# The down product of a PEER layer: 384 of 512 tokens dense, the picked rows of V gathered for the other 128

**Trace summary.** One profiled execution on the slowest core, in us unless ns is written; L12 is line 12 of the kernel. 1 busy time (PEld: TensorE's weight loads), 2 busy tenths in 40 slices (PEclk: granted clock), 3 DMA queues, 4 the chain that ended last, 5 costly groups with the idle time before them and its releaser, 6 DMA issues. The chain is left out here.

```text
span 2740.0 us, 33755 instructions
## 1 busy us (share of the span) xinstructions
PE 2574.8 (94%) x11958; PEld 2083.8 (76%) x11958; DVE 1442.7 (53%) x2579; ACT 782.9 (29%) x1138; POOL 326.0 (12%) x243
## 2 busy tenths in 40 slices
PE   6969888999999999999799999999996998899999
PEld 5747667888888888888688888888883776588877
DVE  3476537897655555555255555555556654433322
ACT  2244422223333333333211111111113243333311
POOL 5149502354000000000000000000000030000000
PEclk8989888999999999999899999999998899899999
DMA  6223212244454454454565556566651100232222
GB/s 222 70 77 109 89 65 70 97 144 139 156 178 164 162 183 176 149 184 176 185 190 185 184 184 188 189 188 191 187 167 71 43 32 24 69 100 93 97 92 87
DMA packets 169124, 366.72 MB, mean 134 GB/s; under 512 B 10848, under 2 KB 77280, under 8 KB 166624
## 3 DMA queue, kind: packets, MB, share of 16 engines
q1 hardware_dynamic: 166752, 332.30, 37.2%
q0 software_dynamic: 2304, 33.56, 2.9%
HBM read 296.61 MB, written 69.21 MB: 134 GB/s over the span
## 5 line engine op out<-in xcount | busy, mean ns | idle before, releaser
L1147 DVE TENSOR_TENSOR p_lo<-p_raw,p_hi 128x1024 fp32r<-128x1024 f32 x230 | 281.6, 1225 | 643.8 <-ACT p_hi L1076 329.0
L58 PE MATMUL ps<-p_h_hi,p_hi 128*128 128x512 f32 x1152 | 464.3, 403 | 11.7 <-DVE p_h_lo L197 10.9
L59 PE MATMUL ps<-p_h_lo,p_hi 128*128 128x512 f32 x1152 | 450.9, 391 | 0.0
L60 PE MATMUL ps<-p_h_hi,p_lo 128*128 128x512 f32 x1152 | 450.5, 391 | 0.0
L58 PE MATMUL ps<-p_w_hi,p_hi 128*128 128x512 f32 x1024 | 406.0, 396 | 15.6 <-DVE p_w_lo L1281 15.6
L59 PE MATMUL ps<-p_w_lo,p_hi 128*128 128x512 f32 x1024 | 405.8, 396 | 0.0
L60 PE MATMUL ps<-p_w_hi,p_lo 128*128 128x512 f32 x1024 | 405.6, 396 | 0.0
L1076 ACT ACTIVATE p_hi<-p_raw 128x1024 fp32r<-128x1024 f32 x126 | 133.6, 1060 | 589.0 <-PE ps L60 589.0
L1058 ACT ACTIVATE p_hi<-p_raw 128x1024 fp32r<-128x1024 f32 x144 | 152.3, 1058 | 399.4 <-PE ps L60 399.4
L58 PEld LDWEIGHTS ps<-p_h_hi,p_hi 128*128 128x128 f32 x1152 | 217.8, 189 | 58.2 <-issue 10.2
L60 PEld LDWEIGHTS ps<-p_h_hi,p_lo 128*128 128x128 f32 x1152 | 217.3, 189 | 45.8
(11 more groups left out here) (320 smaller groups left out, 3726.1 us busy)
## 6 DMA issues: line engine op xcount, KB each, us to landing
p_raw<-U_d SPq DMA_DIRECT2D x128, 512.0 KB, 3.6
p_raw<-V_d SPq DMA_DIRECT2D x128, 512.0 KB, 3.6
activations<-p_q SPq DMA_DIRECT2D x128, 256.0 KB, 2.1
gates<-p_dense POOLq DMA_DIRECT2D x16, 2048.0 KB, 9.4
p_big<-gates SPq DMA_DIRECT2D x32, 1024.0 KB, 7.7
p_big<-activations SPq DMA_DIRECT2D x32, 1024.0 KB, 9.9
a_w_raw<-w_ada_d SPq DMA_DIRECT2D x48, 512.0 KB, 3.6
f_raw<-w_gu_d SPq DMA_DIRECT2D x44, 512.0 KB, 3.5
```

The costliest lines, as they stand in the source:

```text
L58: pe.matmul(out, w_hi, x_hi, start=start, stop=False)
L59: pe.matmul(out, w_hi, x_lo, start=False, stop=False)
L60: return pe.matmul(out, w_lo, x_hi, start=False, stop=stop)
L1147: dve.tensor_tensor(lo[:, r % 2, :], raw[:, r, :], hi[:, r % 2, :].bitcast(F32), ALU.subtract).then_inc(lo_ready, 1)
```

**Starting point.**

| | us |
|---|---|
| median of 3 runs | 2744.23 (2730.9 to 2744.83) |
| profiled execution | 2741.7 |
| its span, first to last instruction | 2740.0 |
| TensorE busy in the span | 2574.8 (94%) |
| VectorE busy | 1442.7 (53%) |
| ScalarE busy | 782.9 (29%) |
| GpSimd busy | 326.0 (12%) |

**Reference program.**

```python
u = expert_u[idx]
act = gelu(einsum('cd,chkd->chk', xb, u))
w = g * act
return einsum('chk,chkd->cd', w, expert_v[idx])
```

**Change tried.** The 512 tokens are divided: 384 (`DTOK`) stay in the dense down product, and the last 128 are done by their picks. The up product is left as it is, for all 512 tokens. In detail:

- Gates are built for 384 tokens: 6 laps of 12 tiles in place of 8; the last 28 tiles of the up product have no gates beside them.
- The dense down product's moving operand is 384 columns wide. Groups hold 8 tiles instead of 4. The second group buffer is put over `h_hi` and `h_lo`, so SyncE waits for the end of the up product before group 1.
- The copy to `w_hi` moves from VectorE to ScalarE (`weights_hi`). VectorE forms the product of tile v+1 right after `w_lo` of tile v.
- For the 128 tokens, now one on each partition, VectorE computes two index tables of 128 entries per token: `v_row`, the row of V, and `a_cell`, the place of the token's activation in DRAM. For each of the 128 picks GpSimd issues two indirect DMAs: `fetch_row` brings one row of V (4 KB) to each partition, in one of 8 buffers laid over `dense`, and `fetch_cell` brings one 4-byte activation to each partition. VectorE multiplies the cells with the gates, 16 picks at a time, and adds row times weight to `y_tok`, one instruction of 1024 elements for each pick (`slot`). The slots are put behind tiles 8 to 125 (`SLOT_TILE`), about one to a tile.
- At the end TensorE waits for all 128 slots and transposes `y_tok` into columns 384 to 512 of the eight banks. `summed_y`, for which VectorE's additions wait, is now raised by these transposes and no longer by the last tile's matmuls.

```diff
-    FIRST, MIDDLE, LAST = 28, 96, 4
+    FIRST, MIDDLE, LAST = 28, 72, 28
+    DTOK = DT * P
+    PICKED = NH * TOPK
-    LAPS, PER_LAP = 8, MIDDLE // 8
+    LAPS, PER_LAP = 6, MIDDLE // 6
-    GT = 4
+    GT = 8
+    AHEAD = 8
+    SLOT_TILE = [8 + s * 118 // PICKED for s in range(PICKED)]
+    FETCH = 16
...
                 group(0, 0, True)
+                sp.wait_ge(projected, BLOCKS)
                 group(1, 1, True)
...
+                def fetch_row(s):
+                    if s >= AHEAD:
+                        pool.wait_ge(slot_done, s - AHEAD + 1)
+                    pool.indirect_dma_start(rows[:, s % AHEAD, :], None, v_rows,
+                                            bass.IndirectOffsetOnAxis(ap=v_row[:, s:s + 1], axis=0)).then_inc(row_in[s % AHEAD], 16)
+                def fetch_cell(s):
+                    pool.indirect_dma_start(slot_w[:, s:s + 1], None, a_cells,
+                                            bass.IndirectOffsetOnAxis(ap=a_cell[:, s:s + 1], axis=0)).then_inc(cell_in[s // FETCH], 16)
+                pool.wait_ge(named, 2)
+                for b in range(2):
+                    pool.wait_ge(g_stored[b], 16 * (SUBS // 2))
+                for s in range(AHEAD):
+                    fetch_row(s)
+                for b in range(2):
+                    pool.wait_ge(a_stored[b], 16 * (TILES // 2))
+                for s in range(2 * FETCH):
+                    fetch_cell(s)
+                for s in range(AHEAD, PICKED):
+                    fetch_row(s)
+                    if s - AHEAD + 2 * FETCH < PICKED:
+                        fetch_cell(s - AHEAD + 2 * FETCH)
...
-                        mm = three_pass(pe, ps[:, m, :], hi[:, r % 2, s], lo[:, r % 2, s], w_hi[:, r % 2, :], w_lo[:, r % 2, :], start, stop)
-                        if stop:
-                            mm.then_inc(summed_y, 1)
+                        mm = three_pass(pe, ps[:, m, 0:DTOK], hi[:, r % 2, s], lo[:, r % 2, s], w_hi[:, r % 2, :], w_lo[:, r % 2, :], start, stop)
+                    if stop:
+                        pe.wait_ge(slot_done, PICKED)
+                        for m in ORDER:
+                            pe.transpose(ps[:, m, DTOK:TOK], y_tok[:, m * P:m * P + P], ident[:]).then_inc(summed_y, 1)
...
+                def weights_hi(v, r, first=False):
+                    act.wait_ge(full_done, v + 1)
+                    if not first:
+                        act.wait_ge(mixed, v - 1)
+                    act.activation(w_hi[:, r % 2, :], full[:, r % 2, 0:DTOK], ACT.Copy).then_inc(w_hi_done, 1)
...
+                def slot(s):
+                    if s % FETCH == 0:
+                        k = s // FETCH
+                        a = slice(s, s + FETCH)
+                        dve.wait_ge(cell_in[k], 16 * FETCH)
+                        dve.tensor_tensor(slot_w[:, a], slot_w[:, a], g_of[:, a], ALU.mult).then_inc(slot_ready, 1)
+                        dve.wait_ge(slot_ready, k + 1)
+                    dve.wait_ge(row_in[s % AHEAD], 16 * (s // AHEAD + 1))
...
+                        ins = dve.scalar_tensor_tensor(out=y_tok[:], in0=rows[:, s % AHEAD, :], scalar=slot_w[:, s:s + 1], in1=y_tok[:],
+                                                       op0=ALU.mult, op1=ALU.add)
+                    ins.then_inc(slot_done, 1)
+
+                weigh(0)
+                for v in range(TILES):
+                    rest_of(V0 + v, v % 4)
+                    weights_lo(v)
+                    if v + 1 < TILES:
+                        weigh(v + 1)
+                    for s in range(PICKED):
+                        if SLOT_TILE[s] == v:
+                            slot(s)
```

More of the change, by code:

```diff
@@ L861, in peer @@
         iota, names = sb("iota", [P, TOPK]), sb("names", [P, NKEYS])
-        choice = [sb(n, [P, TOK]) for n in ("choice_i", "choice_j", "choice_g")]
+        choice = [sb(n, [P, DTOK]) for n in ("choice_i", "choice_j", "choice_g")]
         dense = sb("dense", [P, 2, NKEYS, SUB])
-        w_hi, w_lo = sb("w_hi", [P, 2, TOK], F32R), sb("w_lo", [P, 2, TOK], F32R)
+        rows = dense[:].rearrange("p b j c -> p (b j c)").rearrange("p (r d) -> p r d", d=D)
+        w_hi, w_lo = sb("w_hi", [P, 2, DTOK], F32R), sb("w_lo", [P, 2, DTOK], F32R)
+        lane = sb("lane", [P, 1])
+        v_row, a_cell = sb("v_row", [P, PICKED], U32), sb("a_cell", [P, PICKED], U32)
+        slot_w = sb("slot_w", [P, PICKED])
         landed = [sem(f"landed{r}") for r in range(4)]
@@ L873, in peer @@
         HOT_FREE, BANK_FREE = 4, 4
+        named, row_in = sem("named"), [sem(f"row_in{r}") for r in range(AHEAD)]
+        cell_in = [sem(f"cell_in{g}") for g in range(PICKED // FETCH)]
+        slot_ready, slot_done = sem("slot_ready"), sem("slot_done")
         g_in, a_in = [sem("g_in0"), sem("g_in1")], [sem("a_in0"), sem("a_in1")]
@@ L937, in _ @@
                         group(2 * i + gp, gp)
-                        for r in range(4):
-                            v_load(8 * i + (GT * gp + r), r)
+                        for t in range(GT):
+                            v_load(2 * GT * i + (GT * gp + t), t % 4)
             @block.gpsimd
@@ L1026, in _ @@
                 for x in range(3):
-                    for t in range(TT):
+                    for t in range(DT):
                         mm = pe.transpose(ps[:, 4 + x, t * P:t * P + P], tok[:, x, t, :], ident[:])
@@ L1041, in _ @@
                     tile(U0 + t, t)
[L1042 to L1050, removed]
+                pe.wait_ge(evicted, DTOK // BATCH + BANK_FREE)
+                for v in range(4):
+                    down(v, v, start=v == 0)
+                with pe.Fori(1, TILES // 4 - 1) as i:
+                    for t in range(4):
+                        down(4 * i + t, t)
+                for v in range(TILES - 4, TILES):
+                    down(v, v, stop=v == TILES - 1)
                 out_norms.sums(pe, ones[:], 0, 0, KD)
@@ L1272, in weigh @@
                         dve.wait_ge(w_done, v - 1)
[L1273 to L1278, removed]
@@ L1279, in weigh @@
-                    dve.tensor_copy(w_hi[:, t % 2, :], full[:, t % 2, :]).then_inc(w_hi_done, 1)
-                    dve.wait_ge(w_hi_done, v + 1)
[L1281 to L1291, removed]
+                    dve.tensor_tensor(full[:, v % 2, 0:DTOK].rearrange("p (s c) -> p s c", c=SUB),
+                                      act_in[g % 2][:, t * DTOK:(t + 1) * DTOK].rearrange("p (s c) -> p s c", c=SUB),
+                                      G[g % 2].rearrange("p (s j c) -> p s j c", j=GT, c=SUB)[:, :, t, :], ALU.mult).then_inc(full_done, 1)
```

75 lines of the change are left out of this document (50 added, 25 removed).

**Effect.** The kernel now needs 5.3% less time.

The changed kernel takes 2594.7 us (median of 4 runs, 2592.4 to 2597.0) against 2744.45 us: a ratio of 0.9466, 95% interval 0.9435 to 0.9496. The forecast was 2580 us, in a range of 2545 to 2780.

What follows compares the result with a forecast made beforehand. TensorE was taken to bound both products, with DMA nearly level after the change. 2741.7 - 33.7 (gates) - 135.8 (down product) + 3.7 + 1.7 (its ends) = 2577.6 us; 2.5 from profile to median gave 2580, range 2545 to 2780.

Steps and rivals of the forecast that it cites:

- the down product's 582.4 us: Down product: 4.55 us per tile, 4.41 for bytes plus 0.15 for cells and group borders; 135.8 us less than before.
- Columns: Down-product matmuls of 384 columns: 0.181 us apart with a fixed part of 0.023 us, 4.34 us per tile; proportion gave 0.175.
- TensorE alone: Rival: in the down product TensorE alone sets the pace, 555.5 us, total 2553 us, by proportion 2535; chance 0.22.
- DMA: Down product: 1.442 MB per tile take 4.41 us at 327 GB/s, plus 0.15 for cells and the moment behind each group.
- GpSimd: Down product: issuing two indirect DMAs per tile takes GpSimd about 1.5 us each, 3.0 us per tile.
- the dear gather: Rival: gathers' issue costs GpSimd 2.97 us each or holds VectorE 1.18, using up the gain; kernel slower; chance 0.22.
- VectorE and GpSimd: Down product: each gather costs VectorE between 0 and 2.08 us by interference; taken as under 0.48 us, the room available.
- V's rows: Down product: V's loads get no surcharge for their row pitch; by the skill's 207 GB/s a tile would need 5.34 us.
- VectorE's work: Down product: VectorE's instructions, slot included, take 3.58 us per tile, under TensorE's 4.34.
- Gates: Up product: building gates for a quarter fewer records, 256 at 0.131 us each, saves 33.7 us.
- Both ends: Down product's start and end: +3.7 us for group 0's larger load, +1.7 us for transposes before the closing additions.
- The signs that were named: Right: matmuls 0.18 us apart, slots without waits, DMA share near 1, stage 582 us; wrong: stretched VectorE, falling clock.

Runs made afterwards that it cites:

- e9: The kernel of e4_no_gather with down-product matmuls of 256 columns in place of 384, another 128 tokens' products left out; 2487.3 us.
- e1_smooth: Changed kernel with each group's 3.15 MB load of gates and activations issued as six portions behind V tiles, starting earlier; 2545.7 us.
- e7_rows_twice: Changed kernel with each row gather from pick 8 on made a second time into unread spare buffers; 2683.7 us.
- e6: Changed kernel with VectorE's slots cut from 1024 to 8 elements, all gathers and waits kept; 2601.0 us.
- e4_no_gather: Changed kernel with only the first 8 rows fetched and no cells, VectorE's slots reusing those rows; 2540.6 us.
- e5: Changed kernel with each V tile read from one contiguous 512 KB piece instead of 128 rows lying 512 KB apart; 2584.7 us.
- e3_no_cells: Changed kernel without the 128 cell gathers, the 128 tokens' activations left out of the product; 2585.8 us.

**Why the prediction was right, point by point.**

- **Direction and size.** Right: 2594.7 us lies in the range, 14.7 above the forecast. But that the down product's 582.4 us came within 6 us of the measured 588.2 is luck. The sum has 4.41 us per tile for the bytes, 564.5 us, where TensorE's 4.17 us, 534 us, set the pace: 31 us too much. It has about 18 us (0.14 per tile as added up, 0.15 as said) for the borders and the cells, where 54 us were lost: 36 us too little.
- **Columns.** "I take 0.181, since the fixed part shows in two shapes" failed; the lower bound, proportion, is what was measured (0.174, and e9). The fixed part came from plain fp32 matmuls of two different lines; it does not carry over to fp32r. That is 0.17 us per tile, 22 us, in the rival "TensorE alone"; the forecast's own sum, which goes by DMA, doesn't hold this term.
- **DMA.** "So a tile's bytes need 5.06, 4.41 or 4.10 us. I take the middle" was too slow: 354 GB/s (e1_smooth) give 4.07 us, and 372 (e7_rows_twice, at a share of 1.00) 3.88 us. The row at 352 GB/s in the earlier trace rows had a share of only 0.92, so it did not show the engines at their most. TensorE sets the pace between borders. What the step counted as 0.15 us per tile, 19 us, for cells and the moment behind each group is the real loss: 54 us in all, some 9 of them left once the bursts are gone. The prediction named V's tile behind the group. It did not follow the lateness through the queue, and it left out that the group itself comes late and that the clock falls behind the pauses. From a group's issue to its first product are 16 us, and to V's next need four tiles, 17 us; 3.15 MB, one V tile and four gathered rows are 5.8 MB, by my estimate 16 us even at 360 GB/s.
- **GpSimd.** 1.5 us per gather was taken. Measured were 0.94 with short slots (e6, median) and 1.35 to 1.38 on the mean beside VectorE's full ones, 1.83 in the rows above and 2.62 once at most. The mean is far from the 2.97 us of the dear gather.
- **VectorE and GpSimd.** The price was put on the wrong side. VectorE's `lo` lasts 1.225 us on the mean with the gathers beside it and in e4_no_gather without them; the gather is held (e6). So the 2.08 us of the earlier trace rows do not carry over to it. The Trainium skill ("SBUF — State Buffer", section "Who interferes with whom") says of the ports that the two engines share: "Issue order, not op shape, decides who blocks." In this stage only the gathers are seen to wait.
- **V's rows.** No surcharge was right as far as e5 can tell. The Trainium skill's figure of 207 GB/s for a pitch of 512 KiB ("DMA: Bandwidth & Descriptors", section "Latency and other measured facts") was measured with 16 KiB per partition; with V's rows of 4 KB nothing of the kind shows here.
- **VectorE's work.** 3.58 us per tile forecast; idle for 0.83 of 4.17 us, so 3.4 us measured.
- **Gates.** 33.7 forecast, 29.3 measured twice. The step divided a line's busy time by its records, but the last matmul's tail lies under the next line's first. The distance should be taken over a stretch that includes the neighbours: 29.3 / 256 = 0.114 us.
- **Both ends.** +3.7 and +1.7 forecast, +4.2 and +1.7 measured.
- **The rest of the kernel.** +4.2 us in parts that the change doesn't touch. They differ between kernels by more: see below.
- **The signs that were named.** Of those for right, the matmuls were 0.174 us apart, no slot waited for its row, and the stage took 588 us; the DMA share was 0.85 at 295 GB/s over the stage, not near 1 at 315. Of those for wrong, one came: the granted clock fell behind the pauses, though at the group borders and not between all tiles. It cost 18 us, and no term of the sum held it.

**What to carry to other kernels.**

When a change adds traffic of its own to a stage, compare not the mean rate but the worst queue: how many microseconds a big load has until its own first use, what small load stands behind it in the same queue, and what all engines' traffic needs in that time. Issue big loads in portions from the moment their buffer is free; here that was worth 49 us at equal bytes, a third of what the whole change had gained. Part of such a loss is the lower clock behind each pause of TensorE, so a pause costs more than its length. And read the cost of a matmul from distances of its own type and width, never from busy time divided by count.

**What the runs showed that was not expected.**

Behind the down product nothing differs between the kernels, yet that rest took 644.5 us in e3_no_cells, 657.8 us in the changed kernel, and 654.6 to 657.3 us in all other traces. The first 100 us of it, first row changed kernel, second e3_no_cells:

```profile
1933.00:2033.00 100.00, 70.67 (x248) 50.39 (x249) 61.09 (x66) 27.12 (x41) 1.86 (x1) 0.76 0.21 73
```

```profile
1939.00:2039.00 100.00, 68.75 (x284) 46.67 (x285) 70.57 (x74) 29.63 (x45) 4.73 (x4) 0.88 0.23 78
```

The granted clock is 0.88 there in one and 0.76 in the other: a stretch in which TensorE is busy 0.7 of the time, and spends more or less of it at the lower of its two levels. The kernel before has both kinds of runs too: about 2731 us at a mean clock of 0.967 to 0.971, and about 2744 at 0.960 to 0.964. What tips it is not known. Differences under 13 us between single runs should be read from stages, not from totals.
